# A decoder block with expert retrieval: a scores buffer of its own, the next group's front beside the last selection, x read twice, coefficients placed in eight blocks

## The diff under test

`scores` and `cands` get memory of their own. `xh` gives up its memory and lies in `g_r`; x is read into `hn` for the first norm, normalised in place, and read again into `xh` ahead of the output projection. With that, EARLY of group g is spread from unit 64g - 84 (group 1: 2) to 64g - 36, and LATE from 64g - 36 to 64g + 12, so that the selection of one group and EARLY of the next lie beside each other over 32 units. The coefficients of a row tile are placed on the diagonals in eight blocks of 4 in place of four blocks of 8, which halves `zcoef`; the waits on either side count accordingly.

```diff
--- before.py
+++ after.py
@@ -76,9 +76,8 @@
 QN = 4
 NU = SLOTS // QN
 LAG = 3
-FIRST_1 = 23
-EARLY_FROM = 9
-LATE_AHEAD = 20
+EARLY_AHEAD = 84
+LATE_AHEAD = 36
 LATE_INTO = 12
 
 
@@ -126,7 +125,7 @@
     spread([("front", 0, s) for s in LATE[12:]], 0, 22)
     for g in range(1, GROUPS):
         u0 = 2 * g * NU
-        spread_units([("front", g, s) for s in EARLY], u0 - 2 * NU + (FIRST_1 if g == 1 else EARLY_FROM), u0 - LATE_AHEAD)
+        spread_units([("front", g, s) for s in EARLY], max(2, u0 - EARLY_AHEAD), u0 - LATE_AHEAD)
         spread_units([("front", g, s) for s in LATE], u0 - LATE_AHEAD, u0 + LATE_INTO)
     for t in DENSE:
         u0 = (t + 1) * NU
@@ -155,8 +154,8 @@
             elif i == 0 and tile:
                 out.append(("coef", tile - 1, 0))
         else:
-            if i % 8 == 0 and i < 24:
-                out.append(("place", tile, i // 8 + 1))
+            if i % 4 == 0 and i < 28:
+                out.append(("place", tile, i // 4 + 1))
             n = ROWED.index(tile)
             if i == NU - 1:
                 out.append(("sum", tile, 0))
@@ -281,7 +280,7 @@
         keyT = sb("keyT", [P, 2, P])
         eps_t = sb("eps_t", [P, 1])
         rows = sb("rows", [P, RING, D])
-        zcoef = sb("zcoef", [P, 4, 16, 32])
+        zcoef = sb("zcoef", [P, 4, 8, 32])
         dump = sb("dump", [P, CW], mybir.dt.bfloat16)
         small = sb("small", [P, 128])
         top_v = sb("top_v", [P, GT, 2, TOPK])
@@ -307,9 +306,10 @@
         keys_f = sb("keys_f", [P, 2, P])
 
 
-        SIZES = dict(wbuf=WBUFS * KD * CW, rot=GT * T_ALL, xh=GT * D, actT=KD * GT * P, qa=GT * 512, ka=GT * P,
+        SIZES = dict(wbuf=WBUFS * KD * CW, rot=GT * T_ALL, actT=KD * GT * P, qa=GT * 512, ka=GT * P,
                      va=(GT + 1) * P, kTa=(GT + 1) * P, probs=HEADS * 2 * P, probsT=HEADS * 2 * P, spare=512,
-                     attT=4 * GT * P, qk_m=GT * D, vg=2 * GT * D, state=4 * RV, retT_hn=2 * D, pqT=2 * GT * P)
+                     attT=4 * GT * P, qk_m=GT * D, vg=2 * GT * D, state=4 * RV, retT_hn=2 * D, pqT=2 * GT * P,
+                     scores=GT * 2 * PH * NKEY)
         arena = sb("arena", [P, sum(SIZES.values())])
         begins = dict(zip(SIZES, itertools.accumulate(SIZES.values(), initial=0)))
 
@@ -317,7 +317,6 @@
             return arena[:, begins[name]:begins[name] + SIZES[name]]
         wbuf = in_arena("wbuf").rearrange("p (b k n) -> p b k n", b=WBUFS, k=KD)
         rot = in_arena("rot").rearrange("p (t n) -> p t n", t=GT)
-        xh = in_arena("xh").rearrange("p (t d) -> p t d", t=GT)
         actT = in_arena("actT").rearrange("p (k t) -> p k t", k=KD)
         qa = in_arena("qa").rearrange("p (t n) -> p t n", t=GT)
         ka = in_arena("ka").rearrange("p (t n) -> p t n", t=GT)
@@ -354,13 +353,16 @@
         zdiag = zcoef[:, :, :, :].rearrange("p j i c -> p j (i c)")
         v_r, g_r = vg[:, 0], vg[:, 1]
 
+
+        xh = g_r
+
         def retT(g):
             return retT_hn.rearrange("p (k t) -> p k t", k=KD)
 
         def hn(tile):
             return retT_hn.rearrange("p (t d) -> p t d", t=GT)[:, tile % GT]
-        scores = vg[:, :, :, :].rearrange("p a b d -> p (a b d)").rearrange("p (t s k) -> p t s k", t=GT, s=2 * PH)
-        cands = vg[:, :, :, :].rearrange("p a b d -> p (a b d)").rearrange("p (t h c) -> p t h c", t=GT, h=PH)
+        scores = in_arena("scores").rearrange("p (t s k) -> p t s k", t=GT, s=2 * PH)
+        cands = in_arena("scores").rearrange("p (t h c) -> p t h c", t=GT, h=PH)
 
         def col(n, w=1):
             return small[:, n:n + w]
@@ -377,6 +379,7 @@
         set_up = sem("set_up")
         keys_turned = sem("keys_turned")
         keys_kept = sem("keys_kept")
+        x_again = [sem(f"x_again{t}") for t in range(GT)]
         x_landed = [sem(f"x_landed{t}") for t in range(GT)]
         w_landed = [sem(f"w_landed{b}") for b in range(WBUFS)]
         filled = sem("filled")
@@ -472,14 +475,19 @@
                     tile = g * GT + t
                     if not is_first(g):
                         sp.wait_ge(stored[t], 32 * g)
+                        sp.wait_ge(filled, fill_count(g - 1, ("hT", t, 0), 1))
                         sp.wait_ge(dve_made, dve_count(g - 1, ("KR", t, 0), "k"))
                     r0 = tile * P
-                    sp.dma_start(xh[:, t], x[bass.ds(r0, P), :]).then_inc(x_landed[t], 16)
+                    sp.dma_start(hn(tile), x[bass.ds(r0, P), :]).then_inc(x_landed[t], 16)
                     sp.dma_start(rot[:, t], rot_table[bass.ds(r0, P), :]).then_inc(x_landed[t], 16)
                     if is_first(g) and t == 0:
                         sp.dma_start(const[:], const_table).then_inc(consts_landed, 16)
                 for n, (name, which, c0, cw) in enumerate(CHUNKS):
                     buffer, landed = chunk(name)
+                    if name == "WO0":
+                        for t in range(GT):
+                            sp.wait_ge(filled, fill_count(g, ("retT", t, 0), 1))
+                            sp.dma_start(xh[:, t], x[bass.ds((g * GT + t) * P, P), :]).then_inc(x_again[t], 16)
 
                     if n >= WBUFS:
                         last = LAST_USE[CHUNKS[n - WBUFS][0]]
@@ -784,15 +792,15 @@
                         pe.wait_ge(vsum_read, rowed(tile))
                     else:
                         pe.wait_ge(keys_kept, 1)
-                if i % 8 == 0:
-                    pe.wait_ge(coef_placed, 4 * rowed(tile) + i // 8 + 1)
+                if i % 4 == 0:
+                    pe.wait_ge(coef_placed, 8 * rowed(tile) + i // 4 + 1)
                 for j in range(QN):
                     n = GATHER[("v", tile, i, j)]
                     pe.wait_ge(row_landed[n % RING], landed_in(n))
                 for half in range(2):
                     for j in range(QN):
                         n = GATHER[("v", tile, i, j)]
-                        last = pe.matmul(vsum[half][32 * j:32 * j + 32, :], zcoef[:, j, i % 16],
+                        last = pe.matmul(vsum[half][32 * j:32 * j + 32, :], zcoef[:, j, i % 8],
                                          rows[:, n % RING, half * CW:(half + 1) * CW],
                                          start=(i == 0), stop=(i == NU - 1))
                 last.then_inc(used_pe, 1)
@@ -847,21 +855,19 @@
                     act.wait_ge(x_landed[t], g * 32 + 32)
                     tile = g * GT + t
                     if g:
-                        act.wait_ge(stored[t], 32 * g)
-                        act.wait_ge(hn_loaded, 1)
-                    act.activation(hn(tile), xh[:, t], ACT.Square, accum_out=col(SS + t)).then_inc(act_step, 1)
+                        act.wait_ge(filled, fill_count(g - 1, ("rmix", GT - 1, 0), 3))
+                    act.activation(v_r[:, t], hn(tile), ACT.Square, accum_out=col(SS + t)).then_inc(act_step, 1)
                     act.wait_ge(act_step, next_step())
                     act.activation(col(RMS + t), col(SS + t), ACT.Sqrt, bias=eps_t[:, 0:1],
                                    scale=1.0 / D).then_inc(act_made, 1)
                     act.wait_ge(dve_made, dve_count(g, stage, "rstd"))
-                    act.activation(hn(tile), xh[:, t], ACT.Copy, scale=col(RSTD + t)).then_inc(act_made, 1)
+                    act.activation(hn(tile), hn(tile), ACT.Copy, scale=col(RSTD + t)).then_inc(act_made, 1)
                 elif kind == "V":
-
-                    if not is_first(g):
-                        act.wait_ge(dve_made, dve_count(g - 1, ("index", None, PH - 1), "index"))
                     drain_to(g, stage, 0, v_r[:, t, n * CW:(n + 1) * CW])
                     act.sem_inc(act_made, 1)
                 elif kind == "G":
+                    if g:
+                        act.wait_ge(stored[t], 32 * g)
                     drain_to(g, stage, 0, g_r[:, t, n * CW:(n + 1) * CW], ACT.Silu)
                     act.sem_inc(act_made, 1)
                 elif kind == "heads":
@@ -943,6 +949,8 @@
                     drain_to(g, stage, 0, pqT[:, :, :].rearrange("p a b -> p (a b)"))
                     act.sem_inc(act_made, 1)
                 elif kind == "keys":
+                    if n == 0 and g:
+                        act.wait_ge(dve_made, dve_count(g - 1, ("index", None, PH - 1), "index"))
                     drain_to(g, stage, 0, scores[:, :, 2 * n:2 * n + 2, :],
                              view=lambda b: b[:, :].rearrange("p (t s k) -> p t s k", t=GT, s=2))
                     act.sem_inc(act_made, 1)
@@ -966,7 +974,7 @@
                     else:
                         n = rowed(a)
                         if n >= 2:
-                            act.wait_ge(coef_placed, 4 * (n - 1))
+                            act.wait_ge(coef_placed, 8 * (n - 1))
                         act.activation(coefT[:, n % 2], bank[:, 0:P], ACT.Copy).then_inc(coef_turned, 1)
                     act.wait_ge(coef_turned, a + 1)
                     act.sem_inc(free, 1)
@@ -1266,6 +1274,8 @@
```

(15 more changed lines are left out.)

## The program it belongs to

```python
h = x
h = h + hybrid_mixer(rms_norm(h, norm_mix), ...)   # one input projection 1024 -> 5888, windowed
                                                   # attention and retention, gated merge, output projection
h = h + peer_ffn(rms_norm(h, norm_ffn), ...)
return rms_norm(h, norm_final)

def peer_ffn(hn, w_query, sub_keys_1, sub_keys_2, expert_u, expert_v):
    q = (hn @ w_query).reshape(T, 8, 2, 128)
    s1, s2 = q[:, :, 0] @ sub_keys_1.T, q[:, :, 1] @ sub_keys_2.T     # 128 scores each
    v1, i1 = top_k(s1, 16); v2, i2 = top_k(s2, 16)
    pick = top_k(v1[..., :, None] + v2[..., None, :], 16)             # 16 of 256, for each of 8 heads
    index, gate = i1 * 128 + i2 at pick, softmax(score at pick)
    coef = gate * gelu(hn . expert_u[index])                          # 128 rows of 4 KB for each token
    return sum(coef * expert_v[index])
```

## Where the time went without the edit

| | |
|---|---|
| median of 3 runs | 4135.05 us (4133.79 to 4139.33) |
| the profiled execution | 4135.06 us, span 4133.0 us |
| TensorE matmul busy | 2861.6 us (69%) |
| VectorE busy | 2251.2 us (54%) |
| ScalarE busy | 411.0 us (10%) |
| GpSimd busy | 1484.2 us (36%) |
| moved by DMA | 1140.73 MB, 276 GB/s |
| chain that ended last | PE 56%, DVE 30%, DMA 7%, issue 4% |

### One profiled run, no edit

How to read it: one execution, slowest core, us unless ns; L and a number is a source line. 1 busy time by engine, 2 the same in 40 slices (tenths; PEclk the granted TensorE clock), 3 DMA queues, 4 the chain that set the end, 5 groups by cost and what they waited for, 6 DMA issues and landing times.

```text
span 4133.0 us, 30152 instructions
## 1 busy us (share of the span) xinstructions
PE 2861.6 (69%) x9786; PEld 1713.7 (41%) x9786; DVE 2251.2 (54%) x5412; ACT 411.0 (10%) x871; POOL 1484.2 (36%) x1552
## 2 busy tenths in 40 slices
PE   8996028896314888642278786523469999999997
PEld 4545013444102443531144434412236666666663
DVE  2216984436895655789856547898644433333101
ACT  1211001201000221110112211100000000000000
POOL 0002332224543443454324334543334334333334
PEclk9998558998656999775589998755579999999998
DMA  4246655579965989896568778966799888898878
GB/s 152 93 153 259 216 201 206 216 263 353 348 240 215 343 327 346 309 373 246 196 224 339 270 267 331 363 244 224 303 337 339 306 314 312 309 336 309 296 262 302
DMA packets 388651, 1140.73 MB, mean 276 GB/s; under 512 B 28752, under 2 KB 99408, under 8 KB 382352
## 3 DMA queue, kind: packets, MB, share of 16 engines
q0 software_dynamic: 221648, 806.72, 53.2%
q1 hardware_dynamic: 157776, 282.28, 19.1%
q10 hardware_dynamic: 9072, 49.81, 3.0%
HBM read 1092.56 MB, written 46.14 MB: 276 GB/s over the span
## 4 chain that ended last, share of the span: by engine, by line
PE 56%; DVE 30%; DMA 7%; issue 4%; ACT 2%; POOL 1%; SPq 0%; DVEq 0%; ACTq 0%; POOLq 0%
PE work L573 22%; PE work L777 21%; DVE rows L1371 12%; PE vsum L795 5%; DMA rows<-in_peer_u,index_of 5%; DVE one_a L1414 3%; DMA rows<-in_peer_v,indexT 2%; PE work L766 2%; PE work L738 2%; PE work L567 2%; DVE arena L1048 1%; DVE one_b L1416 1%; DVE arena L1329 1%; DVE arena L1321 1%; DVE sel L1333 1%
## 5 line engine op out<-in xcount | busy, mean ns | idle before, releaser
L559 POOL DMA_INDIRECT rows<-in_peer_u,index_of x1024 | 988.6, 965 | 2048.3 <-DVE dots L1371 893.1
L1371 DVE CUSTOM_DVE_ANT_0 rows<-rows,hn_now 128x1024 f32<-128x1024 f32 x1024 | 1196.4, 1218 | 151.6 <-DMA rows<-in_peer_u,index_of 124.5
L573 PE MATMUL work<-arena 128*128 128x512 f32 (+1 forms) x2176 | 977.8, 607 | 57.6 <-issue 27.3
L777 PE MATMUL work<-arena 128*128 128x512 f32 x2048 | 908.8, 602 | 26.1 <-DMA arena<-c_dram 26.1
L777 PEld LDWEIGHTS work<-arena 128*128 128x128 f32 x2048 | 637.4, 314 | 306.4 <-issue 58.8
L559 POOL DMA_INDIRECT rows<-in_peer_v,indexT x512 | 488.5, 954 | 582.3 <-PE vsum L795 252.4
L573 PEld LDWEIGHTS work<-arena 128*128 128x128 f32 x2176 | 427.1, 200 | 562.9 <-issue 553.1
L766 PE MATMUL work<-one_b,one_a 128*128 128x128 f32 x1024 | 219.3, 381 | 568.6 <-DVE one_b L1416 568.5
L1426 DVE TENSOR_TENSOR arena<-work,arena 128x512 f32<-128x512 f32 x128 | 88.6, 692 | 742.1 <-PE work L777 742.1
L766 PEld LDWEIGHTS work<-one_b,one_a 128*128 128x128 f32 x1024 | 189.9, 276 | 622.8 <-DVE one_b L1416 619.9
L795 PE MATMUL vsum<-rows,zcoef 128*32 128x512 f32 x2048 | 300.6, 714 | 195.6 <-DMA rows<-in_peer_v,indexT 195.6
(11 more groups left out here) (155 smaller groups left out, 1420.9 us busy)
## 6 DMA issues: line engine op xcount, KB each, us to landing
arena<-in_w_in SPq DMA_DIRECT2D x44, 2048.0 KB, 10.4
arena<-in_peer_v SPq DMA_DIRECT2D x16, 4096.0 KB, 15.7
arena<-in_peer_w_query SPq DMA_DIRECT2D x16, 2048.0 KB, 17.2
c_dram<-stage_c ACTq DMA_DIRECT2D x32, 1024.0 KB, 7.8
arena<-c_dram SPq DMA_DIRECT2D x64, 512.0 KB, 24.9
arena<-in_w_ret_branch SPq DMA_DIRECT2D x8, 2048.0 KB, 8.7
arena<-in_w_out SPq DMA_DIRECT2D x8, 2048.0 KB, 8.2
rows<-in_peer_u,index_of POOLq DMA_INDIRECT x1024, 6.4
```

What stands on the lines that cost most here:

```text
L559: pool.indirect_dma_start(rows[:, n % RING], None, table, bass.IndirectOffsetOnAxis(ap=places, axis=0),).then_inc(row_landed[n % RING], 16)
L573: last = pe.matmul(bank[:, 0:cw], lhs[:, k], weights[:, k, c0:c0 + cw], start=(k == 0), stop=(k == steps - 1))
L777: last = pe.matmul(bank[:, :], by_key[:, :, b], slab[:, bg % 2, b, half * CW:(half + 1) * CW], start=(b == 0), stop=(b == BG - 1))
L1371: dve.tensor_tensor_reduce(out=rows[:, n % RING], in0=rows[:, n % RING], in1=hn_now[:], scale=1.0, scalar=0.0, op0=ALU.mult, op1=ALU.add, ...
```

## Measured

New time over old: 0.9419, so faster.

| | before | after |
|---|---|---|
| median, 4 runs each | 4134.49 us | 3895.58 us (3891.18 to 3898.15) |
| ratio | | 0.9419, 95% interval 0.9402 to 0.9435 |
| span of the profiled execution | 4133.0 us | 3889.4 us |
| head: start to the first dot product | 349.6 us | 349.1 us |
| middle: first dot product to unit 211 | 2677.2 us | 2434.0 us |

A unit's time is the start of the dot product that opens it; unit 211 is where the program order begins its dense stages. Everything that was won lies in the middle. In the windows view (length; PE, PEld, DVE, ACT, POOL busy; clock, DMA share, GB/s) the kernel before, cut there, has

What follows compares the result with a forecast made beforehand. No resource was full in the 2680 us middle; with the overlap, gathers at a DMA share of 0.83 would bound it at 2447 us, 233 less. 4135 - 233 = 3902, about 3900 us, range 3770 to 4050.

Steps and rivals of the forecast that it cites:

- The ends: First 360 us with group 0's front and last 1093 us, TensorE's: the change leaves both as they are.
- The mechanism: In the 2680 us middle, one engine's wait is filled by the other's work; more units per stage hide its latency.
- two thirds of EARLY beside the selection: In the middle, the change lays two thirds of EARLY beside the selection of the group before.
- Then the gathers become the nearest limit: Whole middle reaches a DMA share of 0.83: 2031 / 0.83 = 2447 us, 233 less, with VectorE at 76%.
- The small costs: Second reading of x: 13 us of transfers, mostly hidden; sixteen more small placements and their waits: some us of VectorE.
- The way to the other side: EARLY's clock falls from 0.89 to 0.64, 1037 us becoming 1442; if all shows, 4307 us; slower given 0.07.

## Afterwards

### Why the prediction was right, and for which wrong reason

The forecast was 3900 us in a range from 3770 to 4050; the kernel takes 3895.58 us, down from 4134.49 (ratio 0.9419, interval 0.9402 to 0.9435).

**The main cause.** EARLY, the matmul-heavy front of a group, now lies beside the selection of the group before (`top`, `pick` and `index`, VectorE's work) and over 48 of every 64 units instead of 35. VectorE, which before waited for EARLY's results in one stretch while TensorE had little to do in the next, is idle for 574 us of the middle, the stretch between the first dot product and unit 211, where it was idle for 818 us; that is the whole gain (2677.2 to 2434.0 us). Its waits for the results of EARLY's stages fell from 419 to 202 us. With everything else of the change kept and only the stages put back at their old units the kernel took 4137.16 us, 0.9992 of the one before (0.9982 to 1.0003). The Trainium skill's page "Perfetto Trace Analysis", under "Optimization Strategy", says that where the most-contended engine changes over time, "performance may be improved by interleaving those regimes". The runs here agree, by 239 us.

**The ends were kept, rightly.** The forecast left the front of the first group and the dense tail alone. They took 349.6 and 1106.2 us before, 349.1 and 1106.3 us after.

**The mechanism was right, but not for every stage.** The forecast said that one engine's wait is filled by the other's work, and that stages with more units to lie in hide more of their latency. Both count, but the second only for EARLY, and the number of shared units, those with both EARLY and a selection, matters less than "two thirds of EARLY beside the selection" suggests. With the two side by side over 21 units in place of the change's 32, but each about as dense as before (EARLY over 37 units), the kernel took 3993.35 us. With EARLY over 48 units and the selection pressed into 21 of them it took 3890.10 us, no longer than the change. With 32 shared units and EARLY of groups 2 and 3 over 37 units it took 3962.07 us. So sharing at about the old density gives 141 to 172 us of the 239 (by the ratios 0.9658 to 0.9583 of the three runs with EARLY over 37 units; 83 to 93 of them were won before unit 44, where group 1's EARLY lies the same way in all these runs), and the rest, 67 to 98 us, is EARLY's spread over 48 units, which needs the sharing: 64 units do not hold 48 and the 21 to 32 of the selection one behind the other. How thinly the selection is spread gives nothing (3996.84 us with it thin, 3993.35 us with it dense, EARLY over 37 units in both).

**The step that failed is the one that gave the number:** "Then the gathers become the nearest limit", with 0.83, the best DMA share of a long stretch before, as a ceiling for the whole middle, 2031 / 0.83 = 2447 us. The middle took 2434 us at a share of 0.83, and yet 0.83 was no ceiling. It is a mean over stretches of several kinds: quiet ones, with neither EARLY nor a selection, at 0.97 to 1.00 (units 28 to 44, 92 to 108 and 156 to 172), those with EARLY alone at 0.93 and 1.01, and the shared ones of units 44 to 76 and 108 to 140 at 0.82 and 0.77. With gathers of half the bytes these two shared stretches did not move (378.8 to 378.5 us, 448.6 to 451.5 us), and the whole middle fell by only 88 us. The amount of transfers is nearly the same before and after, so whatever sets the length, the share is that amount divided by it; that the best stretches of before had just the later mean was luck. Where the transfers do bind is in the quiet units and those with EARLY alone: 78 of the 88 us came from stretches that had a share of 0.92 to 1.01. Between units 44 and 204 the quiet units take 7.0 to 8.9 us each in the kernels with whole rows, with the DMA engines at 0.91 to 1.02.

**Why the thinner EARLY wins** was not tried by itself, and VectorE's waits show two reasons. With EARLY over 37 units and begun as early as in the change, 27 units in 64 are quiet instead of 16, units 44 to 81 take 13.5 us each instead of 12.0 (499.4 and 442.7 us), and VectorE waits 31 us longer than in the change for gathered rows and 24 us longer for EARLY's results. With EARLY over 37 units but begun 11 units later, and the selection as thin as in the change, only 16 units in 64 are quiet, and the kernel still takes 3996.84 us; there VectorE waits 85 us longer for EARLY's results and 6 us longer for rows. So fewer units at the floor of the transfers is not the whole reason: with EARLY thin VectorE also waits less for EARLY's results.

**What paces the shared stretches** is no single engine: VectorE is busy for 0.81 of units 44 to 76, TensorE for 0.68, the DMA engines for 0.82, and they wait for each other's results in the one program order. In its three longest groups of waits for VectorE's results TensorE waited 65 us there, VectorE in its three longest for TensorE's and ScalarE's 28 us, and for gathered rows 4 us. With the dot products over half the channels VectorE lost 67 us of work in these units and the stretch 41 us, 61%; over the whole middle it lost 441 us and the middle 159 us, 36%, for the quiet stretches gave nothing (units 92 to 108: 124.2 to 124.0 us) and those with EARLY alone next to nothing (units 76 to 92: 166.5 to 164.5 us). The other 39% of the work taken out of units 44 to 76, 26 us, became idle time of VectorE: 21 us are its wait for gathered rows, which rose from 4 to 25 us with the DMA share at 0.91 instead of 0.82. On the chain that ended last, the dot products fell from 28.6% of these units to 9.5%, the projections' matmuls rose from 12.2% to 31.0% and the gathers from 2.4% to 5.6%. So TensorE and the transfers are both close behind VectorE; how the 39% divide between them is not settled by these runs. The same page of the Trainium skill, under "Identifying the Most-Contended Engine", advises to optimize first the engine of the highest occupancy, and judges TensorE and the DMA engines by other measures than their busy time. In the shared stretches the runs agree as far as VectorE goes: it is the busiest of the engines that are judged by their busy time, and less work for it made them shorter. In the quiet units 92 to 108 VectorE is busy for 0.75 and the DMA engines for 1.00; there less work for VectorE gave nothing, and half the gathered bytes 15 us (124.2 to 109.0). No run took work from TensorE, so its part in the shared stretches is not measured.

**The small costs** were put at 13 us of transfers for the second reading of x, mostly hidden, and some us of VectorE for the placements. With the stages at their old units and all the rest of the change kept, the kernel took 0.9992 of the time before (0.9982 to 1.0003): the rest costs nothing that can be measured.

**The way to the other side came in small part at most.** It was that TensorE, no longer busy without breaks, would get the clock of the selection stretches, 0.64, and need 405 us more. The granted clock in the shared stretches is 0.80 to 0.82, a mixture of its two levels, where EARLY had about 0.89 and the selection about 0.64 before: EARLY's matmuls got less than before, but far from 0.64. Over the middle the clock rose from 0.75 to 0.78, and TensorE's busy time grew by 36 us, not by 405.

### What to carry to other kernels

When two kinds of stage alternate and each leaves another engine idle, first free the memory that keeps them apart, then spread the heavier kind over as many steps as the dependences allow: here EARLY's spread over 48 units in place of 37 gave 67 to 98 of the 239 us, and with it 21 shared units did as well as 32. A step whose transfers fill the DMA engines has a floor of its own, and VectorE's work in it was free: with half of the dot products' work gone, the quiet units 92 to 108 took 124.0 us in place of 124.2. A busy share averaged over such stages is not a ceiling, even where it predicts the time: look for the stretches near 1.0, and halve the traffic to see which of them move.

### What the runs showed of the hardware that was not expected

With gathers of 2 KB rows instead of 4 KB the DMA engines stayed busier than the bytes say: in units 44 to 76 they moved 188 GB/s at a share of 0.58 where they had moved 303 GB/s at 0.82. Divided by the share that is 324 against 370 GB/s.

The dot product over 512 instead of 1024 channels took 683 ns instead of 1217 (medians). An estimate from these two, if the time is linear in the length: 2 x 683 - 1217 = 149 ns of it are fixed.
